# Stream tiles in another order, and the small transfers moved from SyncE's queue to those of ScalarE and GpSimd

## The chip, the cores and the metric

The kernel runs on 8 cores of one Trainium2 chip. Every core runs the same program on its own copy of the weights' stream and its own window of tokens; there is no exchange between cores. The metric is device time in microseconds of the slowest core.

## What is computed

One decoder layer on 256 tokens of width 1024: a Gated DeltaNet mixer and a Native Sparse Attention mixer side by side, merged through sigmoid gates, then a PEER layer that fetches 16 of 16,384 experts per token and head.

```python
h = rms_norm(x, norm_mix)
proj = h @ w_in
qkv, z, beta_in, a_in, q_n, kv_n, gate_n, merge = jnp.split(proj, _split_points(), axis=-1)
qkv = jax.nn.silu(causal_depthwise_conv(qkv, conv_w))
...
a_mat = jnp.where(strict, jnp.einsum('bhnid,bhnjd->bhnij', k_beta, k) * decay, 0.0)
tri = a_mat + jnp.eye(c, dtype=a_mat.dtype)
u = lax.linalg.triangular_solve(tri, v * beta[..., None], left_side=True, lower=True, unit_diagonal=True)
...
gate_a, gate_b = jnp.split(merge, 2, axis=-1)
mixed = (jax.nn.sigmoid(gate_a) * ya + jax.nn.sigmoid(gate_b) * yb).astype(x.dtype)
x = x + mixed @ w_out
x = x + peer_ffn(rms_norm(x, norm_ffn), w_query, sub_keys, expert_u, expert_v)
```

## The kernel before

The five engines run programs written out by hand, each in its own order, and meet at semaphores. Each core owns the last 32 of its 256 window tokens; the delta rule and the attention keys need all 256.

All weight matrices arrive as a **stream** of 78 tiles of 128 x 1024 floats (512 KB) in a ring of 18 slots (`NSLOT`, six late tiles lie elsewhere). SyncE issues them in order of number; from tile 18 on it waits until TensorE has used the tile that held the slot (`tiles_used`, `occupant`). The order is keys `T_K` (4 tiles), `T_NK` (4), `T_Q`, `T_NQ`, `T_CMP`, `T_Z` (4 each), half of the merge gates `T_MERGE` (8), values `T_V` (4), the other half `T_MERGE2` (8), then the output matrices and the PEER queries. `project` multiplies one tile with all 256 tokens (8 products of 128 x 256), `rows` takes four tiles with the core's own 32 tokens, ScalarE copies the result out (`rows_out`), `to_columns` turns it back on TensorE, and VectorE's `fold` stores it in `mg` (merge gates) or `zT`. There are four merge groups; before, two stand in the middle of TensorE's program (L594, L599) and two between the steps of the triangular inverse (L704, L742).

Between the tiles SyncE also carries small transfers, in place in its program, and each waits for its data there: after tile 17 the bias table goes out to `bias_scratch` and comes back as `BTrev` (L357 to L364); after tile 22 the **diagonal blocks** of the matrix `AT` (16 x 16, eight block rows) go out to `u_scratch` (`blocks_out`, four on SyncE, four on ScalarE, L367 and L971) and come back as `Ub` (L371); VectorE inverts them there in `Tb` (L1290 to L1314, `solved`); ScalarE writes `t_scratch` (L982); after tile 35 SyncE fetches the inverted blocks into `TT` (`blocks_in`, all eight, L372 to L377, `T16_in`). TensorE waits for `T16_in` at L642, turns `TT` (L647), and builds the whole inverse in levels of 32, 64 and 128, with value tiles (`v_tile`) between the steps. VectorE's program has, behind the inversion of the blocks, the query's convolution, the biases `BT` and `nq` (L1318 to L1330), for which TensorE's attention scores wait (L571 to L573).

At the end 32 indirect transfers of 1 MB each (L1642) fetch the chosen experts.

## Time and profile before

| | |
|---|---|
| median of 3 runs | 283.96 us (280.95 to 284.27) |
| the profiled execution's own time | 284.38 us |
| its span, slowest core (5) / fastest core (7) | 282.6 / 271.8 us |
| TensorE, VectorE, ScalarE, GpSimd busy | 69%, 51%, 25%, 19% of the span |
| stream and other tables on SyncE's queue | 43.96 MB |
| experts on GpSimd's queue | 33.87 MB |

Up to about 170 us the program is one long mixture of dependent steps on TensorE, VectorE and ScalarE beside the stream; behind that the expert fetches fill the DMA engines. In timeline rows the first number is the start, the second the length from the first of a group's start to its last end; the bracket tells how long the engine sat idle before and what ended it. In the profile a matrix product of 32-bit floats counts as two instructions, so `x64` are 32 products.

### The profile page before, as it was taken

Reading aid. Unit: us, or ns where it says so; the run is one execution under the profiler, and the core shown is the slowest. Engines: PE = TensorE matmul, PEld = TensorE weight load, DVE = VectorE, ACT = ScalarE, POOL = GpSimd, SP = SyncE. Lnnn points to the kernel's source line nnn. Section 1 sums busy time; section 2 is a strip of 40 time slices with the busy share of each in tenths; the row PEclk is TensorE's granted clock in tenths of the full one; section 3 lists DMA queues with packets and bytes.
Section 4 is the critical chain, followed back from the end, with each engine's and each line's share of the span. In section 5 each row is a group of like instructions: output and inputs, shape, how many; then the busy total and the mean of one; then the engine's idle time right before and its main releaser. Section 6 shows DMA issues by size and latency. Waiting matters only on the chain.

```text
span 282.6 us, 5589 instructions; the slowest of 8 cores (271.8 to 282.6 us)
## 1 busy us (share of the span) xinstructions
PE 195.2 (69%) x2303; PEld 141.7 (50%) x2303; DVE 145.3 (51%) x409; ACT 70.9 (25%) x185; POOL 54.2 (19%) x56
## 2 busy tenths in 40 slices
PE   8799998995859999989998888134302644333333
PEld 8678977873647999869996677000000100000000
DVE  2416555949903326353033327764798864454462
ACT  4412284212442354432031101150202110000003
POOL 3700000000001200000000012727400884454000
PEclk9999999999795799996569979755555555555555
DMA  6999985859979997984575971999999999999990
GB/s 186 299 308 333 331 305 191 243 176 366 314 179 369 341 299 235 313 232 148 174 274 180 294 293 19 331 292 324 341 341 351 333 351 337 350 346 346 343 360 19
DMA packets 22538, 78.88 MB, mean 279 GB/s; under 512 B 6557, under 2 KB 7589, under 8 KB 18544
## 3 DMA queue, kind: packets, MB, share of 16 engines
q1 hardware_dynamic: 15840, 43.96, 47.6%
q0 software_dynamic: 4912, 33.87, 34.9%
q10 hardware_dynamic: 1760, 0.69, 1.1%
q8 instruction: 18, 0.29, 0.5%
q14 instruction: 8, 0.07, 0.1%
HBM read 78.11 MB, written 0.40 MB: 278 GB/s over the span
## 4 chain that ended last, share of the span: by engine, by line
PE 42%; DMA 27%; DVE 15%; issue 10%; ACT 2%; POOL 2%; ACTq 0%; SPq 0%; DVEq 0%; POOLq 0%
PE ps L391 37%; DMA arena<-in_experts,arena 20%; DMA arena<-in_x 2%; DMA arena<-in_tokw 2%; DMA u_scratch<-arena 2%; POOL arena L1642 1%; DVE arena L1301 1%; PE ps L647 1%; PE ps L414 1%; DMA arena<-u_scratch 1%; PE ps L732 1%; DVE arena L1266 1%; DVE arena L1200 1%; DVE arena L1501 1%; DVE arena L1499 1%
## 5 line engine op out<-in xcount | busy, mean ns | idle before, releaser
L391 PE MATMUL ps<-arena 128*32 128x256 f32 (+9 forms) x628 | 76.5, 427 | 50.1 <-DVE arena L1567 42.0
L391 PEld LDWEIGHTS ps<-arena 128*32 128x32 f32 (+4 forms) x628 | 45.7, 167 | 77.5 <-DVE arena L1567 66.2
L391 PE MATMUL ps<-ring,arena 128*32 128x128 f32 (+3 forms) x960 | 41.1, 313 | 29.6 <-DVE arena L1567 16.7
L391 PEld LDWEIGHTS ps<-ring,arena 128*32 128x32 f32 (+1 forms) x960 | 29.9, 126 | 38.6 <-DVE arena L1567 20.2
L1582 DVE CUSTOM_DVE_ANT_0 arena<-arena 128x1024 f32<-128x1024 f32 x28 | 34.3, 1223 | 21.3 <-DMA arena<-in_experts,arena 21.3
L391 PE MATMUL ps<-arena,ring 128*128 128x256 f32 x192 | 43.7, 382 | 0.2 <-ACT arena L926 0.2
L1642 POOL DMA_INDIRECT arena<-in_experts,arena x28 | 36.2, 1292 | 36.0 <-PE ps L391 20.4
L391 PEld LDWEIGHTS ps<-arena,ring 128*128 128x128 f32 x192 | 35.9, 191 | 5.5 <-issue 0.5
L1134 ACT ACTIVATE arena<-arena 128x1 f32<-128x1 f32 x32 | 6.5, 203 | 69.6 <-DVE arena L1582 69.6
L1200 DVE SCALAR_TENSOR_TENSOR arena<-arena,small 128x256 f32<-128x256 f32 x24 | 11.6, 484 | 13.5 <-ACT arena L926 12.9
L894 ACT ACTIVATE arena<-ps 128x128 f32<-128x128 f32 (+1 forms) x17 | 4.8, 282 | 43.9 <-PE ps L391 43.9
L1567 DVE SCALAR_TENSOR_TENSOR arena<-cst,arena 128x32 f32<-128x32 f32 x32 | 8.1, 252 | 8.6 <-ACT arena L1134 8.6
L1623 POOL MEMSET xt<- 128x512 f32 x1 | 0.5, 525 | 57.3 <-PE ps L391 57.3
L1630 POOL COPY arena<-arena 128x1024 f32<-128x1024 f32 x1 | 1.2, 1165 | 51.5 <-DVE arena L1475 51.5
L1208 DVE SCALAR_TENSOR_TENSOR arena<-arena 128x256 f32<-128x256 f32 (+1 forms) x10 | 4.0, 398 | 7.4 <-ACT arena L1032 5.5
L1355 DVE COPY arena<-ps 128x128 f32<-128x128 f32 x5 | 1.4, 289 | 12.3 <-PE ps L414 12.3
L1642 POOL DMA_INDIRECT ring<-in_experts,arena x3 | 3.8, 1268 | 15.6 <-PE ps L391 15.1
L925 ACT ACTIVATE arena<-ps 128x256 f32<-128x256 f32 x8 | 3.1, 384 | 14.7 <-PE ps L391 14.7
L414 PE MATMUL ps<-cst,arena 128*128 128x128 f32 x18 | 6.0, 343 | 0.0
L1582 DVE CUSTOM_DVE_ANT_0 arena<-ring,arena 128x1024 f32<-128x1024 f32 x4 | 4.9, 1223 | 1.8 <-DMA ring<-in_experts,arena 1.7
L1176 DVE TENSOR_TENSOR arena<-ps,par 128x512 f32<-128x512 f32 x4 | 2.8, 689 | 4.8 <-PE ps L441 4.8
L414 PEld LDWEIGHTS ps<-cst,arena 128*128 128x128 f32 x18 | 2.5, 146 | 4.4 <-issue 3.3
(260 smaller groups left out, 223.6 us busy)
## 6 DMA issues: line engine op xcount, KB each, us to landing
ring<-in_stream SPq DMA_DIRECT2D x72, 512.0 KB, 9.6
arena<-in_stream SPq DMA_DIRECT2D x6, 512.0 KB, 8.5
arena<-in_tokw SPq DMA_DIRECT2D x2, 592.0 KB, 5.1
arena<-in_x SPq DMA_DIRECT2D x2, 512.0 KB, 5.0
arena<-in_experts,arena POOLq DMA_INDIRECT x28, 19.2
cst<-in_consts ACTq DMA_DIRECT2D x1, 281.0 KB, 9.5
arena<-bias_scratch SPq DMA_DIRECT2D x4, 64.0 KB, 2.1
msk<-in_masks POOLq DMA_DIRECT2D x1, 144.0 KB, 6.8
```

Source lines behind the costliest of these rows:

```text
L391: return pe.matmul(o, lhsT, rhs, start=start, stop=stop, skip_group_check=True)
L414: m = pe.transpose(bank(b, j * P, P), rowbuf[:, group % 2, j * P:(j + 1) * P], ident)
L647: m = pe.transpose(bank(g, q * P, P), TT[:, i, h0 + q, :], ident)
L732: m = pe.transpose(bank(2 * i, q * P, P), convv[:, q, i * P:(i + 1) * P], ident)
L894: act.activation(rowbuf[:, group % 2, 0:n], bank(b, 0, n), ACT.Copy, scale=scale)\
L925: act.activation(dst[:, n, TAPS - 1:], bank(b, 0, T), ACT.Copy)
L1134: act.activation(gelu[:, n:n + 1], dots[:, n:n + 1], ACT.Gelu_apprx_tanh).then_inc(sem("gelu_done"), 1)
L1200: m = stt(out=dst[:, n, :], in0=src[:, n, j:j + T], scalar=taps[:, w0 + TAPS * n + j:w0 + TAPS * n + j + 1], in1=dst[:, n, :], op0=ALU.mul ...
L1208: return stt(out=out, in0=half_tanh, scalar=1.0, in1=half, op0=ALU.add, op1=ALU.mult)
L1567: stt(out=La[:, n % 2, :], in0=own_of, scalar=gelu[:, n:n + 1], in1=gate_f[:, n:n + 1].broadcast_to([P, QN]), op0=ALU.mult, op1=ALU.mult)\
L1582: dve.tensor_tensor_reduce(prod, gslot[n % GSLOTS][:, 0:D], hrow, 1.0, 0.0, ALU.mult, ALU.add, dots[:, n:n + 1]).then_inc(sem("dots_done"), 1)
L1642: pool.indirect_dma_start(gslot[n % GSLOTS], None, experts, bass.IndirectOffsetOnAxis(ap=eidx[:, n:n + 1], axis=0))\
```

## The change

The stream's order is new: the keys lie at tiles 0, 1, 6 and 11, the first two merge groups at 2 to 5 and 7 to 10, the other two where the first two were, and the values behind them. So TensorE takes two merge groups between the key projections and none between the levels of the inverse; the value tiles there are cut in halves and stand at other steps.

SyncE's queue keeps the stream, the first half of x and the token weights (now without waits between them). The second half of x and the write of the bias table go to ScalarE's queue. GpSimd reads the bias table back, writes the even diagonal blocks, reads `Ub`, writes `t_scratch` and fetches the even inverted blocks; ScalarE writes the odd blocks and fetches the odd inverted ones.

```diff
@@ -37,16 +37,15 @@
 
 
 N_K, N_V, N_Q, N_NK, N_NQ, N_CMP, N_Z, N_MERGE, N_AB, N_OUT, N_WQ, N_SK = 4, 4, 4, 4, 4, 4, 4, 16, 8, 8, 16, 2
-T_K = 0
-T_NK = T_K + N_K
+T_K = (0, 1, 6, 11)
+T_MERGE = (2, 7, 32, 36)
+T_NK = 12
 T_Q = T_NK + N_NK
 T_NQ = T_Q + N_Q
 T_CMP = T_NQ + N_NQ
 T_Z = T_CMP + N_CMP
-T_MERGE = T_Z + N_Z
-T_V = T_MERGE + N_MERGE // 2
-T_MERGE2 = T_V + N_V
-T_B = T_MERGE2 + N_MERGE // 2
+T_V = T_MERGE[3] + N_MERGE // 4
+T_B = T_V + N_V
 T_A = T_B + N_AB // 2
 T_OUT = T_A + N_AB // 2
 T_WQ = T_OUT + N_OUT
...
 
-LATE = {T_OUT + j: NSLOT + j for j in range(4)}
+LATE = {T_WQ + j: NSLOT + j for j in range(4)}
...
 GROUP_COLS = 512
-G_Q, G_NQ, G_Z, G_MERGE, G_B, G_A, G_OUT, G_WQ = 0, 1, 2, 3, 7, 9, 11, 13
+G_MERGE = (0, 1, 5, 6)
+G_Q, G_NQ, G_Z, G_B, G_A, G_OUT, G_WQ = 2, 3, 4, 7, 9, 11, 13
...
             queue.dma_start(diagonal(u_scratch, b), AT[rows, :, :, rows].rearrange("r i h c -> r (i h) c"))\
-                 .then_inc(sem("U_out"), 16)
+                 .then_inc(sem("U_out" if b % 2 else "pool_blocks_moved"), 16)
...
             queue.dma_start(TT[rows, :, :, rows].rearrange("r i h c -> r (i h) c"), diagonal(t_scratch, b))\
-                 .then_inc(sem("T16_in"), 16)
+                 .then_inc(sem("T16_in" if b % 2 else "pool_blocks_moved"), 16)
...
         def _(sp):
-            for i in range(TT_):
-                sp.dma_start(xw[:, i, :], x[i * P:(i + 1) * P, :]).then_inc(sem(f"x{i}_in"), 16)
-
-
-            for first, ahead in ((4, "x0_in"), (0, "x1_in")):
-                sp.wait_ge(sem(ahead), 16)
+            sp.dma_start(xw[:, 0, :], x[0:P, :]).then_inc(sem("x0_in"), 16)
+
+
+            for first in (4, 0):
                 sp.dma_start(tokw_s[:, first:first + 4, :], tokw[:, first:first + 4, :]).then_inc(sem(f"tokw{first}_in"), 16)
...
-                    if n < T_WQ:
+                    if n < T_WQ + 4:
                         sp.wait_ge(sem("YTT_done"), 4)
                     else:
-                        sp.wait_ge(sem("tiles_used"), T_MERGE2 + 8)
...
                 sp.dma_start(slot(n), stream[n]).then_inc(sem(f"slot{place(n)}_in"), 16)
-                if n == NSLOT - 1:
-
-                    sp.wait_ge(sem("bias_read"), 1)
-                    sp.dma_start(bias_scratch, rr[0:H, :]).then_inc(sem("bias_out"), 16)
-                    sp.wait_ge(sem("bias_out"), 16)
-                    for m in range(HPG):
-                        src = bass.AP(bias_scratch.tensor, m * N_BIAS, [[1, QN], [HPG * N_BIAS, G], [1, T]])
-                        sp.dma_start(BTrev[QN * m:QN * m + QN], src).then_inc(sem("BTrev_in"), 16)
-                if n == NSLOT + T_NK:
-
-                    sp.wait_ge(sem("am_evac"), 4)
-                    for b in range(NBLK // 2):
-                        blocks_out(sp, b)
-                    sp.wait_ge(sem("U_out"), 16 * NBLK)
-                    sp.dma_start(Ub, u_scratch).then_inc(sem("U_in"), 16)
-                if n == NSLOT + T_CMP + 1:
-
-                    sp.wait_ge(sem("Tb_out"), 16)
-                    sp.wait_ge(sem("zeroed"), 2)
-                    for b in range(NBLK):
-                        blocks_in(sp, b)
...
-            project(3, T_K)
-            project(4, T_K + 1)
+            project(3, T_K[0])
+            project(4, T_K[1])
+            pe.wait_ge(sem("tok_evac"), 1)
+            rows(0, T_MERGE[0], own_h)
             pe.wait_ge(sem("consts_in"), 16)
             pe.wait_ge(sem("g_ready"), 1)
             for i in range(TT_):
                 mm(bank(7, 16 * i, 8), tri, gg[:, i, :], start=(i == 0))
                 mm(bank(7, 16 * i + 8, 8), ones, gg[:, i, :], start=False)
             mm(ps[0:QN, 7, 32:40], tri[:, P - QN:P], gg[:, TT_ - 1, :], start=False).then_inc(sem("gcl_done"), 1)
-            project(5, T_K + 2)
+            project(5, T_K[2])
...
+            project_part(6, T_K[3], 0, 4)
+            to_columns(1, G_MERGE[1])
+            project_part(6, T_K[3], 4, KT).then_inc(sem("tiles_used"), 1)
+
+
+            pe.wait_ge(sem("gates_fold"), 2)
             arrived(T_NK)
             for q in range(HP):
                 if q == HP - 1:
@@ -591,13 +576,13 @@
 
             pe.wait_ge(sem("cmp_ready"), 1)
             mm(bank(3, 0, 32), kcs, own_of).then_inc(sem("kcT_done"), 1)
-            rows(2, T_MERGE, own_h)
+            rows(2, T_MERGE[2], own_h)
             to_columns(4, G_Z)
             pe.wait_ge(sem("cmp_ready"), 2)
             mm(bank(1, 0, DH)[0:32], own_of, vraw).then_inc(sem("vfold_done"), 1)
...
-            def v_tile(n):
-
-                if n:
-                    pe.wait_ge(sem("proj_evac"), N_K + N_NK + n)
-                project(6, T_V + n)
-
-
-            pe.wait_ge(sem("T16_in"), 16 * NBLK)
+            def v_tile(n, k0=0, k1=KT):
+
+                if k0 == 0:
+                    if n:
+                        pe.wait_ge(sem("proj_evac"), N_K + N_NK + n)
+                    arrived(T_V + n)
+                m = project_part(6, T_V + n, k0, k1)
+                if k1 == KT:
+                    m.then_inc(sem("tiles_used"), 1)
+
+            v_tile(0)
+
+
+            pe.wait_ge(sem("T16_in"), 8 * NBLK)
+            pe.wait_ge(sem("pool_blocks_moved"), 16 * NBLK)
             for g in range(4):
                 i, h0 = g // 2, HP * (g % 2)
-                pe.wait_ge(*[(sem("am_evac"), 5), (sem("cmp_ready"), 4), (sem("gates_fold"), 2), (sem("am_evac"), 5)][g])
+                pe.wait_ge(*[(sem("am_evac"), 5), (sem("cmp_ready"), 4), (sem("gates_fold"), 4), (sem("am_evac"), 5)][g])
                 for q in range(HP):
                     m = pe.transpose(bank(g, q * P, P), TT[:, i, h0 + q, :], ident)
                 m.then_inc(sem("T_done"), 1)
-            v_tile(0)
+            pe.wait_ge(sem("pc_in"), 2)
+            probs_turned(0)
+            v_tile(1, 0, 4)
...
-            pe.wait_ge(sem("proj_evac"), N_K + N_NK + N_V)
-            rows(6, T_MERGE2, own_h)
...
-            to_columns(6, G_MERGE + 2)
...
-            pe.wait_ge(sem("gates_fold"), 4)
-            rows(6, T_MERGE2 + 4, own_h)
...
-            to_columns(6, G_MERGE + 3)
...
+            act.dma_start(xw[:, 1, :], x[P:T, :]).then_inc(sem("x1_in"), 16)
...
+            act.wait_ge(sem("bias_read"), 1)
+            act.dma_start(bias_scratch, rr[0:H, :]).then_inc(sem("bias_out"), 16)
...
-            for b in range(NBLK // 2, NBLK):
+            for b in range(1, NBLK, 2):
                 blocks_out(act, b)
...
-            act.wait_ge(sem("solved"), 1)
-            act.dma_start(t_scratch, Tb).then_inc(sem("Tb_out"), 16)
...
+            values_in(0)
+            act.wait_ge(sem("Tb_out"), 16)
+            act.wait_ge(sem("zeroed"), 2)
+            for b in range(1, NBLK, 2):
+                blocks_in(act, b)
             for g in range(4):
                 act.wait_ge(sem("T_done"), g + 1)
                 act.activation(Tm[:, g // 2, HP * (g % 2):][:, 0:HP], bank(g), ACT.Copy).then_inc(sem("T_ready"), 1)
-            values_in(0)
+            probs_out(0)
+            values_tanh(0)
             for g in range(4):
                 act.wait_ge(sem("Y_done"), g + 1)
...
+            pool.wait_ge(sem("bias_out"), 16)
+            for m in range(HPG):
+                src = bass.AP(bias_scratch.tensor, m * N_BIAS, [[1, QN], [HPG * N_BIAS, G], [1, T]])
+                pool.dma_start(BTrev[QN * m:QN * m + QN], src).then_inc(sem("BTrev_in"), 16)
...
+            pool.wait_ge(sem("am_evac"), 4)
+            for b in range(0, NBLK, 2):
+                blocks_out(pool, b)
+            pool.wait_ge(sem("U_out"), 8 * NBLK)
+            pool.wait_ge(sem("pool_blocks_moved"), 8 * NBLK)
+            pool.dma_start(Ub, u_scratch).then_inc(sem("U_in"), 16)
+            pool.wait_ge(sem("solved"), 1)
+            pool.dma_start(t_scratch, Tb).then_inc(sem("Tb_out"), 16)
+            pool.wait_ge(sem("Tb_out"), 16)
+            pool.wait_ge(sem("zeroed"), 2)
+            for b in range(0, NBLK, 2):
+                blocks_in(pool, b)
```

On ScalarE, around the first value tile and the diagonal blocks (names of semaphores behind `waits`), there stood before:

```order
L1021 ACTIVATE arena,small<-arena,small 128x15 [waits pc_in] x2
L1040 ACTIVATE arena<-ps 128x512 [waits T_done] x4
L925 ACTIVATE arena<-ps 128x256 [waits tiles_used]
L926 ACTIVATE arena<-ps,small 128x256
L1044 ACTIVATE arena<-ps 128x512 [waits Y_done] x4
```

and now:

```order
L1016 ACTIVATE arena,small<-arena,small 128x15 [waits pc_in] x2
L917 ACTIVATE arena<-ps 128x256 [waits tiles_used]
L918 ACTIVATE arena<-ps,small 128x256
L334 DMA arena<-t_scratch 16x16x16 [waits zeroed,Tb_out]
L334 DMA arena<-t_scratch 16x16x16 x3
L1040 ACTIVATE arena<-ps 128x512 [waits T_done] x4
```

The copy of the first value tile's product (L917 and L918, released by `tiles_used`) moved ahead, and the four fetches of odd blocks stand behind it.

On TensorE, at the same place in the program, there stood before:

```order
L391 MATMUL ps<-arena,xt 128x32 [waits qT2_in]
L391 MATMUL ps<-arena,xt 128x32 x7
L647 MATMUL ps<-cst,arena 128x128 [waits am_evac,T16_in]
L647 MATMUL ps<-cst,arena 128x128 x3
```

and now:

```order
L368 MATMUL ps<-arena,xt 128x32 [waits qT2_in]
L368 MATMUL ps<-arena,xt 128x32 x7
L368 MATMUL ps<-arena,ring 128x256 [waits slot4_in]
L368 MATMUL ps<-arena,ring 128x256 x7
L639 MATMUL ps<-cst,arena 128x128 [waits am_evac,pool_blocks_moved,T16_in]
L639 MATMUL ps<-cst,arena 128x128 x3
```

The whole first value tile (8 products of 128 x 256) moved ahead of the wait for the inverted blocks, which are now counted by two semaphores.

On TensorE, behind the first two key tiles, there stood before:

```order
L391 MATMUL ps<-small,cst 128x8 x4
L391 MATMUL ps<-small,cst 32x8
L391 MATMUL ps<-arena,ring 128x256 x8
L391 MATMUL ps<-cst,small 128x128 x16
L391 MATMUL ps<-arena,ring 128x256 x8
L504 MATMUL ps<-cst,arena 128x128 x6
```

and now:

```order
L368 MATMUL ps<-ring,arena 32x128 x32
L368 MATMUL ps<-small,cst 128x8 x4
L368 MATMUL ps<-small,cst 32x8
L368 MATMUL ps<-arena,ring 128x256 x8
L391 MATMUL ps<-cst,arena 128x128
L368 MATMUL ps<-cst,small 128x128 x16
L368 MATMUL ps<-ring,arena 32x128 x32
L368 MATMUL ps<-arena,ring 128x256 x4
L391 MATMUL ps<-cst,arena 128x128
L368 MATMUL ps<-arena,ring 128x256 x4
L489 MATMUL ps<-cst,arena 128x128 x6
```

Two merge groups (32 products of 32 x 128 and one transpose each) now stand ahead of the fourth key tile's end.

## Rows read from the trace of the kernel before

**Rows 1.** The page: the execution, the DMA engines in 40 slices, the chain's shares
```profile
span 282.6 us, 5589 instructions; the slowest of 8 cores (271.8 to 282.6 us)
...
DMA  6999985859979997984575971999999999999990
...
PE 42%; DMA 27%; DVE 15%; issue 10%; ACT 2%; POOL 2%; ACTq 0%; SPq 0%; DVEq 0%; POOLq 0%
```
**Rows 2.** Timeline of SyncE's issues: start, length, line, count
```profile
7.59 19.00 SPq L356 DMA_DIRECT2D ring<-in_stream  x18
...
43.64 1.74 SPq L364 DMA_DIRECT2D arena<-bias_scratch  x4
45.42 2.32 SPq L356 DMA_DIRECT2D ring<-in_stream  x5
51.90 2.67 SPq L329 DMA_DIRECT2D u_scratch<-arena  x4
...
58.83 8.53 SPq L356 DMA_DIRECT2D ring<-in_stream  x13
76.43 6.83 SPq L334 DMA_DIRECT2D arena<-t_scratch  x8
```
**Rows 3.** Chain that ended last, two pieces behind 53 us (start, length)
```profile
53.31 5.12 DMA u_scratch<-arena
58.45 2.29 DMA arena<-u_scratch
```
**Rows 4.** Timeline of TensorE, 9 to 39 us
```profile
9.29 2.10 PE L391 MATMUL ps<-arena 128*128 128x272 f32 x8 [0.61 <-DMA arena<-in_tokw]
...
13.04 2.10 PE L391 MATMUL ps<-arena 128*128 128x272 f32 x8 [1.21 <-DMA arena<-in_tokw]
...
35.25 3.62 PE L391 MATMUL ps<-arena,ring 128*128 128x256 f32 x16
```
**Rows 5.** Timeline of TensorE, 70 to 138 us
```profile
70.43 1.50 PE L391 MATMUL ps<-arena 64*128 64x256 f32 x8 [3.35 <-DVE arena L1330]
...
77.91 1.95 PE L391 MATMUL ps<-ring,arena 128*32 128x128 f32 x64
79.79 0.33 PE L414 MATMUL ps<-cst,arena 128*128 128x128 f32 x1
...
84.62 1.87 PE L391 MATMUL ps<-ring,arena 128*32 128x128 f32 x27 [3.18 <-issue]
...
91.36 3.65 PE L647 MATMUL ps<-cst,arena 128*128 128x128 f32 x16 [0.68 <-DVE arena L1373]
...
134.22 3.64 PE L391 MATMUL ps<-ring,arena 128*32 128x128 f32 x64
```
**Rows 6.** DMA issues: operation, count, KB each, median us from issue to landing
```profile
msk<-in_masks POOLq DMA_DIRECT2D x1, 144.0 KB, 6.8
arena<-in_xown POOLq DMA_DIRECT2D x1, 128.0 KB, 8.4
...
t_scratch<-arena ACTq DMA_DIRECT2D x1, 128.0 KB, 8.6
arena<-t_scratch SPq DMA_DIRECT2D x8, 16.0 KB, 5.1
```
**Rows 7.** Windows: length, PE, PEld, DVE, ACT, POOL busy, clock share, DMA share, GB/s
```profile
27.00:39.00 12.00, 12.00 (x79) 11.06 (x78) 6.47 (x21) 5.82 (x19) 0.58 (x2) 1.00 1.01 342
55.00:57.00 2.00, 2.00 (x11) 1.74 (x10) 1.99 (x4) 1.86 (x3) 0.00 (x0) 1.00 0.48 61
84.60:91.30 6.70, 6.06 (x57) 4.95 (x56) 2.01 (x13) 1.46 (x6) 0.49 (x2) 0.51 0.99 363
```
**Rows 8.** Timeline of ScalarE: the copies behind the first value tile
```profile
98.53 0.38 ACT L925 ACTIVATE arena<-ps 128x256 f32<-128x256 f32 x1 [2.89 <-PE ps L391]
98.81 0.47 ACT L926 ACTIVATE arena<-ps,small 128x256 f32<-128x256 f32 x1
```
**Rows 9.** DMA queues, window 50 to 60 us: packets, MB, share of 16 engines
```profile
q10 hardware_dynamic: 1088, 0.07, 7.5%
```

129 lines of the change are left out of this document (68 added, 61 removed).

## The prediction

> **What bounds the kernel now.** I read the page first. Its chain gives TensorE 42% of the span, DMA 27%, VectorE 15% [rows 1]. The slices of the DMA engines show two parts. From slice 26 on they are full to the end: the expert fetches, which start when the keys' scores are chosen and then run at the DMA engines' rate. So whatever moves the end of the first part moves the end of the kernel by as much, and nothing in this change touches the second part.
>
> In the first part the slices dip (5, 8, 5, 4), because SyncE stands still: it issues 5 tiles at 45.42, then waits with the stream's queue for the diagonal blocks (51.90), and issues no tile before 58.83; the same again for the fetch at 76.43 [rows 2]. A reader may take these dips for lost time. I then read TensorE's waits: behind 13.04 none is ended by a transfer of the stream. The waits that show are for the token weights (0.61 and 1.21) [rows 4], for VectorE behind the inverted blocks (3.35), and one of 3.18 that nothing shown ended [rows 5]. TensorE is busy from 13.04 until the last key tile ends at 38.87 [rows 4]. **A fuller stream therefore brings nothing by itself.** What the stream's pauses do give is idle DMA engines just where the chain goes through memory: `u_scratch` (last block issued at 53.31, landed 5.12 later) and `Ub` (2.29) [rows 3]. In 55 to 57 us the DMA engines move 61 GB/s, against 342 in 27 to 39 us [rows 7].
>
> **The change, part by part.**
>
> *Start.* x's second half on another queue and the token weights without waits can remove at most 0.61 + 1.21 = 1.8 us of TensorE's waits [rows 4]; x's first half now shares the engines with the second and may land later, which gives some back. I take -1.2 (bounds 0 and -1.8).
>
> *Two merge groups earlier.* Each is 32 products and one transpose: 1.95 + 0.33 = 2.3 at full clock [rows 5]. Both stand ahead of the end of the fourth key tile, in the stretch in which TensorE is never idle, and the chain to the diagonal blocks hangs on that tile. +4.6. The tiles are there in time: at 342 GB/s a tile takes 0.52 MB / 342 GB/s = 1.53 us [rows 7].
>
> *The same two groups gone later.* They stood between the levels of the inverse and behind them, where TensorE is busy too; one at full clock (1.95), one at half (3.64) [rows 5], with two transposes 6.3. -6.3.
>
> *The round trip of the blocks.* Before, issue at 51.90 [rows 2], landing of the last at 58.43, `Ub` at 60.74 [rows 3]: 6.5 + 2.3 = 8.8. Now SyncE never pauses. When the blocks go out (about 55 us), 13 tiles are used, so tiles up to number 30 may be issued; the bias table's write, queued behind the first 18 tiles, was in by 43.64 [rows 2], so they were too, and about 2 us sooner now that the start is denser, and at 1.53 us each some 27 are in. So four tiles are queued and two or three more come free while the blocks travel. Small transfers beside a running stream are dear: `t_scratch` (128 KB, issued behind the 13 tiles of 58.83) took 8.6, `xown` (128 KB, GpSimd's queue) 8.4, the masks (144 KB, GpSimd's queue) 6.8 [rows 6]. The last block is issued 53.31 - 51.90 = 1.4 after the first, and lands 8.6 later by the row that also writes to memory: 10.0 instead of 6.5, +3.5. For `Ub` I take the lower of the two loads on GpSimd's queue, 6.8 instead of 2.3, +4.5, since the ring has fewer tiles left to issue. **+8.0**; bounds 0 (as before) and +9.6 (8.4 for `Ub`). VectorE stands still for it, and with it the query's convolution, `BT` and `nq` queued behind, for which TensorE already waited 3.35 at 70.43 [rows 5]; so the delay passes on whole.
>
> The Trainium skill says the same in "DMA: Bandwidth & Descriptors", section "Issuing engines are not separate DMA queues": transfers of all issuing engines run on the same 16 DMA engines, and another issuer saves only the issuing time. By that rule the moves bring SyncE's 2.67 us of issuing and no more; the sum above doesn't use it.
>
> *The fetch of the inverted blocks.* Before, SyncE issued all eight at 76.43 to 83.26, landing in 5.1 [rows 2, 6]: in by 83.26 + 5.1 = 88.4, before TensorE asked at 91.36 [rows 5]. The even four stay hidden on GpSimd. The odd four are now on ScalarE **behind the copy of the first value tile**, and TensorE does that tile just ahead of its wait for the blocks. So the fetch starts only when TensorE has run out of work: copies 0.75 (98.53 to 99.28) [rows 8], 1.4 until the fourth is issued, 5.1 to land [rows 6]. **+7.3**, a wait that was not there, bounds 4.5 (landing in 2.3, as `Ub` [rows 3]) and 10.8 (8.6 [rows 6]). ScalarE's copies of `Tm` queue behind the issues, but TensorE's transposes come first anyway.
>
> *Clock.* Behind the idle of 3.18 the clock is at its lower level, 1.2 GHz (share 0.51) in 84.6 to 91.3 [rows 7], and the 16 transposes at 91.36 take 3.65, about twice what they take at 2.4 GHz [rows 5]: 6.06/2 + 3.65/2 = 4.9 us lost. TensorE now has two longer idles, 3.35 + 8.0 and 7.3. Part of what follows them was at the lower level before. I take +2, between 0 and 4.9.
>
> *At nothing:* the bias table on ScalarE and GpSimd, needed by TensorE only near 65 us; the late tiles' new names; the halved value tiles, whose products are the same and which TensorE did without waits before.
>
> **Sum.** -1.2 + 4.6 - 6.3 + 8.0 + 7.3 + 2 = +14.4. The profiled execution took 284.4 (span 282.6; the median of the three runs is 284.0), so 298.8, **299 us**, 5% slower. Its own range: 293 to 305.
>
> **Rivals.**
> *The round trip is as quick as before* (the ring has run dry when the blocks go out). For it: only tiles whose slot is free can be in the queue. Against it: the count above. X = 0 leaves +6.4: 291 us; with no clock loss 289. 16 in 100.
>
> *Not slower.* The idle of 3.18 at 84.62, which nothing shown ended, and its lower clock (4.9) may go away, as the engines' order and the stream's timing there are new [rows 5, 7]. With the quick round trip and without my clock term: -1.2 + 4.6 - 6.3 + 0 + 7.3 - 8.1 = -3.7, 281 us. It decides only if the round trip costs less than 3.7. 8 in 100.
>
> *The blocks wait their turn.* ScalarE's four blocks were 1088 packets, 68 on each of 16 engines [rows 9]. A tile is 128 rows of 4 KB, 8 per engine in 1.53 us, 0.19 each. If every small packet waits for one of the stream's: 64 x 0.19 = 12.2, then the 5.1 of before: 17.3 + 1.4 - 6.5 = +12.2 for the write, with `Ub` +16.7, 8.7 above my term: 307 us. Against it: that needs eight tiles in flight, and there are six or seven. 15 in 100. The Trainium skill, "DMA: Bandwidth & Descriptors", section "Queues, rings and completion order", has each DMA engine go round between its queues packet by packet; by that rule, the time is this rival's.
>
> **How the numbers follow.** The forecast has 55 in 100, the rivals 16, 8 and 15, and 6 are for what I don't see. A change of 2% (5.7 us, below 278.7 or above 290.1) is about what a measurement of this kernel can tell from none. Faster by over 2%: 3 of the 8 and 4 of the 6, 0.07. Within 2%: 5 of the 8, 7 of the 16, 2 of the 6, 0.14. Slower: 0.79. The range of 285 to 310 holds the forecast and both rivals above it and below it, and leaves out the third case and the tails.
>
> **What would show it.** Right: TensorE's transposes of `TT` idle about 7 us, released by a transfer from `t_scratch` (if by VectorE or ScalarE, that step is wrong); the idle ahead of the attention scores near 11 us instead of 3.35; the last key tile ends some 3 us later; blocks out and back take about 17 us instead of 8.8; the DMA slices show no dips before 60 us. Wrong: `Ub` landing in 2 to 3 us, or blocks landing in 5 (first rival); small transfers over 12 us (third); TensorE's idles behind 150 us or the fetch stage changed by more than 2 us would be causes that I have not named.

## The result, and the profile after

The changed kernel takes 303.75 us (median of 4, 302.89 to 306.32) against 282.58 us for the kernel before in the same comparison: ratio 1.073, 95% interval 1.062 to 1.083. It is slower by 7.3%, where 299 us and 5% were forecast. In some executions one die runs at a lower granted clock, and slower, whatever the kernel is: all ratios, and the times given for the experiments, leave these out. The profiled execution's slowest core is core 2, with a span of 302.0 us against 282.6. These lines of the page answer to [rows 1]:

```profile
span 302.0 us, 5591 instructions; the slowest of 8 cores (290.8 to 302.0 us)
...
DMA  6999999998966997006651993499999999999980
...
PE 38%; DMA 32%; DVE 15%; issue 9%; ACT 3%; POOL 2%; ACTq 1%; DVEq 0%; POOLq 0%
```

One slice is 7.55 us. The dips below 60 us are gone, since SyncE never stands still there for anything but a free place; one row holds the first 60 tiles of the stream (timeline of SyncE, for [rows 2]):

```profile
2.14 135.68 SPq L354 DMA_DIRECT2D ring<-in_stream  x60
```

But the DMA engines' share of the chain went up, from 27% to 32%, though they work more evenly. Then come slices with nothing at all (16 and 17, about 121 to 136 us): the ring has no free place and TensorE, which frees the places, is late. TensorE's timeline says where it became late (start, length, and in brackets the idle time ahead and what ended it; for [rows 4, 5]):

```profile
11.79 1.97 PE L418 MATMUL ps<-cst,arena 128*128 128x128 f32 x8 [5.17 <-DMA cst<-in_consts]
...
45.17 1.89 PE L368 MATMUL ps<-arena,ring 128*128 128x256 f32 x8
...
87.58 2.08 PE L368 MATMUL ps<-arena 64*128 64x256 f32 x8 [12.31 <-DVE arena L1327]
...
102.71 5.41 PE L368 MATMUL ps<-arena,ring 128*128 128x256 f32 x16
120.44 3.67 PE L639 MATMUL ps<-cst,arena 128*128 128x128 f32 x16 [12.33 <-DMA arena<-t_scratch]
```

Three waits are new or longer. The identity matrix is waited for at the start; no wait for token weights is left. The attention scores wait 12.31 us instead of 3.35. And the transposes of `TT`, ahead of which there were 0.68 us, wait 12.33 us for a transfer from `t_scratch`. The chain's two pieces for the solved blocks, GpSimd's issues of them, and the operations with their median time to landing (for [rows 3, 6]):

```profile
61.86 8.51 DMA u_scratch<-arena
...
70.65 7.32 DMA arena<-u_scratch
```
```profile
60.35 2.29 POOL L329 DMA_DIRECT2D u_scratch<-arena  x4 [20.92 <-DVE arena L1268]
70.65 0.59 POOL L1625 DMA_DIRECT2D arena<-u_scratch  x1 [8.01 <-DMA u_scratch<-arena]
```
```profile
arena<-u_scratch POOLq DMA_DIRECT2D x1, 128.0 KB, 7.3
t_scratch<-arena POOLq DMA_DIRECT2D x1, 128.0 KB, 5.0
...
u_scratch<-arena ACTq DMA_DIRECT2D x4, 16.0 KB, 6.1
u_scratch<-arena POOLq DMA_DIRECT2D x4, 16.0 KB, 5.1
arena<-t_scratch POOLq DMA_DIRECT2D x4, 16.0 KB, 3.9
arena<-t_scratch ACTq DMA_DIRECT2D x4, 16.0 KB, 10.1
```

The last row is the new wait. ScalarE issues its four fetches only behind the first value tile's copy (timeline of ScalarE), and then the DMA engines are full of the stream until it has run out of free places (windows: length, PE, PEld, DVE, ACT, POOL busy, clock share, DMA share, GB/s):

```profile
108.15 0.39 ACT L917 ACTIVATE arena<-ps 128x256 f32<-128x256 f32 x1 [5.03 <-PE ps L368]
108.22 0.31 ACTq L334 DMA_DIRECT2D arena<-t_scratch  x1
108.43 0.47 ACT L918 ACTIVATE arena<-ps,small 128x256 f32<-128x256 f32 x1
108.56 2.35 ACTq L334 DMA_DIRECT2D arena<-t_scratch  x3
```
```profile
108.00:112.00 4.00, 0.12 (x1) 0.00 (x0) 1.46 (x3) 0.75 (x2) 0.00 (x0) 0.81 0.99 336
112.00:116.00 4.00, 0.00 (x0) 0.00 (x0) 0.00 (x0) 0.00 (x0) 0.00 (x0) 0.50 1.00 348
116.00:120.00 4.00, 0.00 (x0) 0.00 (x0) 0.00 (x0) 0.00 (x0) 0.00 (x0) 0.50 0.66 202
```

Slowest cores differ from trace to trace, so from here on I use medians over the eight cores of a trace. "Keys" is the end of the last key tile, "blocks" is when ScalarE starts to issue its solved blocks, `Ub` when VectorE goes on with them, "scores" and `TT` when TensorE starts these (with its idle time just ahead), "experts" the first expert fetch. All in us.

| kernel | keys | blocks | `Ub` | scores (idle) | `TT` (idle) | experts | span |
|---|---|---|---|---|---|---|---|
| before | 40.1 | 53.3 | 63.8 | 73.4 (3.9) | 91.8 (0.7) | 168.3 | 277.8 |
| after | 48.0 | 61.2 | 76.9 | 86.5 (9.8) | 120.2 (11.8) | 188.6 | 299.2 |
| e1 identity first | 49.6 | 62.8 | 75.6 | 85.2 (6.1) | 119.9 (9.2) | 188.6 | 301.9 |
| e2 fetch asked for earlier | 47.8 | 61.0 | 79.8 | 89.4 (12.4) | 122.2 (13.9) | 190.4 | 301.8 |
| e3 stream pauses | 48.2 | 61.4 | 68.4 | 79.1 (0.4) | 123.3 (18.7) | 190.9 | 301.6 |
| e4 start alone | 43.9 | 57.1 | 64.7 | 74.3 (2.3) | 93.9 (0.7) | 169.7 | 281.9 |
| e5 all on GpSimd | 47.6 | 60.8 | 78.9 | 88.5 (12.6) | 107.6 (0) | 172.8 | 285.5 |
| e6 two on ScalarE | 48.1 | 61.3 | 79.6 | 89.2 (12.3) | 120.1 (11.5) | 186.9 | 298.0 |
| e7 e5, old start | 45.1 | 58.2 | 84.6 | 94.2 (20.2) | 112.9 (0) | 178.2 | 289.5 |
| e8 two pauses | 44.7 | 57.9 | 69.3 | 78.9 (4.1) | 110.3 (0) | 179.7 | 289.9 |
| e9 order only | 45.8 | 59.0 | 79.2 | 88.8 (13.8) | 110.7 (0) | 179.1 | 291.4 |
| e10 queues only | 43.4 | 56.6 | 66.8 | 76.4 (4.2) | 111.4 (16.0) | 186.9 | 298.4 |
| e11 GpSimd, held back | 47.2 | 60.4 | 77.4 | 87.0 (11.2) | 116.0 (9.1) | 185.0 | 295.4 |
| e12 e5 with e3's pause | 47.4 | 60.6 | 67.7 | 78.7 (0.4) | 105.4 (0) | 171.6 | 282.3 |

From its first two rows the loss of 21.4 us is laid out. The keys end 7.9 later. The blocks' trip (blocks to `Ub`) takes 15.7 instead of 10.5, +5.2. The idle time ahead of `TT` is 11.1 longer. The rest from scores to experts is 94.9 - 0.7 = 94.2 before and 102.1 - 11.8 = 90.3 after, -3.9. Behind the first expert fetch it is 109.5 and 110.6, +1.1. Together 7.9 + 5.2 + 11.1 - 3.9 + 1.1 = 21.4.

These are single traces, and the trip varies most: from 7.4 to 13.6 us over the cores before, from 11.9 to 17.9 after. Up to the end of the trip e2, e5, e6 and e11 run what the changed kernel runs, and the table has 17.0 to 18.8 us for them. So +5.2 is at the low end of what the change does there, and a difference of 2 or 3 us between two trips in the table says little.

### The profile page after: what moved, and what is told of

Read it like the earlier page. It is cut to its first block, busy times and chain, and to the rows that moved or that the text cites. A ratio compares the mean times of both kernels' runs of the same rounds, so it can differ in the third digit from the quotient of the medians.

```text
span 302.0 us, 5591 instructions; the slowest of 8 cores (290.8 to 302.0 us)
## 1 busy us (share of the span) xinstructions
PE 190.1 (63%) x2303; PEld 136.3 (45%) x2303; DVE 144.9 (48%) x409; ACT 70.4 (23%) x185; POOL 61.9 (20%) x70
## 4 chain that ended last, share of the span: by engine, by line
PE 38%; DMA 32%; DVE 15%; issue 9%; ACT 3%; POOL 2%; ACTq 1%; DVEq 0%; POOLq 0%
PE ps L368 33%; DMA arena<-in_experts,arena 20%; DMA cst<-in_consts 3%; DMA arena<-t_scratch 3%; DMA u_scratch<-arena 3%; DMA arena<-u_scratch 2%; DVE arena L1303 1%; POOL arena L1653 1%; PE ps L639 1%; DVE arena L1196 1%; PE ps L418 1%; PE ps L391 1%; ACTq L329 1%; DVE arena L1268 1%; ACTq L334 1%
## 5 line engine op out<-in xcount | busy, mean ns | idle before, releaser
L368 PE MATMUL ps<-arena 128*32 128x256 f32 (+9 forms) x628 | 74.0, 429 | 60.1 <-DVE arena L1562 43.9
L368 PEld LDWEIGHTS ps<-arena 128*32 128x32 f32 (+4 forms) x628 | 43.2, 163 | 88.7 <-DVE arena L1562 68.1
L368 PE MATMUL ps<-ring,arena 128*32 128x128 f32 (+3 forms) x960 | 37.2, 296 | 26.2 <-DVE arena L1562 17.6
L368 PE MATMUL ps<-arena,ring 128*128 128x256 f32 x192 | 46.4, 395 | 0.2 <-ACT arena L918 0.2
L368 PEld LDWEIGHTS ps<-ring,arena 128*32 128x32 f32 (+1 forms) x960 | 27.4, 119 | 34.6 <-DVE arena L1562 21.1
L1207 DVE SCALAR_TENSOR_TENSOR arena<-arena 128x256 f32<-128x256 f32 (+1 forms) x10 | 4.0, 398 | 18.8 <-ACT arena L1027 16.8
L639 PE MATMUL ps<-cst,arena 128*128 128x128 f32 x16 | 3.7, 421 | 12.3 <-DMA arena<-t_scratch 12.3
L639 PEld LDWEIGHTS ps<-cst,arena 128*128 128x128 f32 x16 | 3.3, 224 | 12.7 <-DMA arena<-t_scratch 12.7
L917 ACT ACTIVATE arena<-ps 128x256 f32<-128x256 f32 x8 | 3.1, 385 | 19.9 <-PE ps L368 19.9
L329 POOL DMA_DIRECT2D u_scratch<-arena x4 | 2.3, 577 | 20.9 <-DVE arena L1268 20.9
L418 PE MATMUL ps<-cst,arena 128*128 128x128 f32 x16 | 3.2, 350 | 5.2 <-DMA cst<-in_consts 5.2
L1294 DVE TENSOR_SCALAR arena<-arena 128x8 f32<-128x8 f32 x1 | 0.2, 176 | 12.8 <-DMA arena<-u_scratch 12.8
```

Of the source, the lines that this page charges most:

```text
L329: queue.dma_start(diagonal(u_scratch, b), AT[rows, :, :, rows].rearrange("r i h c -> r (i h) c"))\
L368: return pe.matmul(o, lhsT, rhs, start=start, stop=stop, skip_group_check=True)
L418: m = pe.transpose(bank(4 + 2 * i + first // 4, j * P, P), xn[:, i, k * P:(k + 1) * P], ident)
L639: m = pe.transpose(bank(g, q * P, P), TT[:, i, h0 + q, :], ident)
L917: act.activation(dst[:, n, TAPS - 1:], bank(b, 0, T), ACT.Copy)
L1207: return stt(out=out, in0=half_tanh, scalar=1.0, in1=half, op0=ALU.add, op1=ALU.mult)
```

## The experiments

Kernels of one comparison ran on one chip beside the kernel before; ratios are to that. e1, e2, e3, e5, e6, e11 and e12 edit the changed kernel, e4 and e10 the kernel before; e7 and e8 edit e5, and e9 the changed kernel.

**e1: the identity ahead of x's second half.**

```
+            act.dma_start(cst[:, 0:P], consts[:, 0:P]).then_inc(sem("ident_in"), 16)
             act.dma_start(xw[:, 1, :], x[P:T, :]).then_inc(sem("x1_in"), 16)
-            act.dma_start(cst[:, 0:P], consts[:, 0:P]).then_inc(sem("ident_in"), 16)
```

> The changed kernel with one difference: on ScalarE's queue the second half of x stands behind the identity and the parameters, not ahead of them. Theory (the start): in the changed kernel the first transposes wait for the identity until 11.1 to 11.9 us on all cores, against 7.0 to 9.0 before, and the last key tile ends 7.9 later (median of cores), of which the merge groups are 4.6 and the start 3.1. Then the first transposes start near 8 to 9 and the whole becomes about 3 us faster than the changed kernel's 303.8: near 301. Rival (the density of the start): x's first half is late because it shares the DMA engines with the second half and the token weights, whatever stands first on ScalarE's queue; then the first transposes stay near 11 and the time near 304.

305.36 us, ratio 1.073 (1.069 to 1.078). The wait for the identity is gone, and 5 us of another are there (TensorE of its slowest core):

```profile
7.62 1.04 PE L418 MATMUL ps<-cst,arena 128*128 128x128 f32 x8
8.49 0.61 PE L368 MATMUL ps<-arena 128*128 128x128 f32 x4
14.31 3.56 PE L368 MATMUL ps<-arena 128*128 128x272 f32 x8 [5.21 <-DVE arena L1172]
```

L1172 works on x, whose second half is now the late one; the keys end even later. So the order in ScalarE's queue chooses which load is late, and removes nothing. Of the two expectations each had half: the wait for the identity went, and the time stayed.

**e2: ScalarE asks for its blocks ahead of the value tile's copy.**

```
-            values_in(0)
             act.wait_ge(sem("Tb_out"), 16)
             act.wait_ge(sem("zeroed"), 2)
             for b in range(1, NBLK, 2):
                 blocks_in(act, b)
+            values_in(0)
```

> The changed kernel with one difference: ScalarE issues its four fetches of inverted blocks ahead of the copy of the first value tile, not behind it. Theory (a new wait made by ScalarE's order): TensorE's idle ahead of the transposes of TT, 7.9 to 15.1 us in the changed kernel, goes to 0 on all cores, since the blocks are in before TensorE asks; the time falls by 9 to 13 us, to 291 to 295. Rival (the fetch is slow because the stream runs, wherever it is issued): it is issued some 17 us sooner but takes longer beside a full stream, so that an idle of several us stays; 296 to 301.

306.85 us, ratio 1.077 (1.071 to 1.083): no gain, where both expectations had one. The edit was weaker than meant: on the slowest cores ScalarE reached the issue only at 104.3 instead of 108.2, as its exponentials stand ahead. The fetches then took 12.8 to 14.0 us (median of the four, by core) instead of 5.8 to 11.8. What was gained in asking was lost in landing.

**e3: SyncE stops the stream for the solved blocks.**

```
+                if n == 28:
+                    sp.wait_ge(sem("U_in"), 16)
```

> The changed kernel with one difference: SyncE waits ahead of tile 28 of the stream until the blocks' way out and back has ended (U_in), so that the stream is not running while they travel, as it was before the change. Theory (contention with the stream): from the issue of the diagonal blocks to their return 10.5 us before (median of cores), 15.7 in the changed kernel; with the pause 9 to 11, and the time falls by 4 to 7 us, to 297 to 300. Rival (GpSimd's queue is slow by itself, the stream has no part): the trip stays at 15 to 16 and the time near 304, or above it where the tiles come late.

307.58 us, ratio 1.080 (1.073 to 1.086). The trip is 7.0 instead of 15.7 us, for with 44 GB/s in 61 to 69 us (windows) the four blocks land in 2.3 (GpSimd's timeline shows the wait of 2.10, which was 8.01):

```profile
61.00:69.00 8.00, 8.00 (x39) 6.74 (x39) 5.85 (x13) 2.19 (x4) 2.87 (x5) 1.00 0.28 44
```
```profile
66.31 0.58 POOL L1627 DMA_DIRECT2D arena<-u_scratch  x1 [2.10 <-DMA u_scratch<-arena]
```
```profile
126.11 3.67 PE L641 MATMUL ps<-cst,arena 128*128 128x128 f32 x16 [18.97 <-DMA arena<-t_scratch]
```

The scores start 7.4 sooner, and nearly all of it goes into the next wait: 18.7 instead of 11.8 ahead of `TT`. On seven of the cores TensorE also waits 1.5 to 3.5 us for stream tiles on the way there, a wait that shows nowhere in the changed kernel. Held back, the stream is still running at full rate when ScalarE asks (337 GB/s in 104 to 110 us). The time missed both expectations (297 to 300, and near 304 only for a trip that stays long). A repair of one wait is worth nothing while the one behind it has no fixed end.

**e4: the change's start put into the kernel before.**

```
-                sp.wait_ge(sem(ahead), 16)
...
+            act.dma_start(xw[:, 1, :], x[P:T, :]).then_inc(sem("x1_in"), 16)
```

> The kernel before with only the start of the changed one: x's second half first on ScalarE's queue, the token weights on SyncE's without waits. All else as before. Theory (the start alone costs): the first transposes wait for the identity until about 11 us and the last key tile ends about 3 us later than before (40.1, median of cores); the time rises by 2 to 4 us, to 285 to 287. Rival (what my prediction said): the token weights' waits of 0.6 and 1.2 go and nothing else changes; 281 to 283.

287.75 us, ratio 1.011 (1.004 to 1.017); 285 to 287 was expected. The keys end 3.8 later. So the start costs about 3 to 4 us where it is paid, and 1% in the end, as the trip happened to be shorter behind it (7.6 us, keys to blocks unchanged).

**e5: all eight fetches of inverted blocks on GpSimd.**

```
-            act.wait_ge(sem("Tb_out"), 16)
-            act.wait_ge(sem("zeroed"), 2)
-            for b in range(1, NBLK, 2):
-                blocks_in(act, b)
...
-            for b in range(0, NBLK, 2):
+            for b in range(NBLK):
                 blocks_in(pool, b)
```

> The changed kernel with one difference: all eight fetches of inverted blocks stand on GpSimd's queue, right behind the write of t_scratch, and none on ScalarE's. Theory (packets take turns): when GpSimd issues, near 91 us, the stream has run dry, since TensorE has freed no slot for ten us; so 128 packets per DMA engine pass in some 5 to 8 us and are in before TensorE asks near 104. Its idle of 8 to 15 goes to 0 to 1 on all cores and the ratio to the kernel before falls from 1.073 by 0.03 to 0.045, to 1.03 to 1.045. Rival (the wait only hides another one: tile, copy or VectorE): TensorE's idle at the transposes of TT stays above 5 us under another name, and the ratio above 1.055.

290.56 us, ratio 1.020 (1.012 to 1.029), better than the 1.03 to 1.045 expected. No wait is left ahead of `TT`, on core 2 just so:

```profile
100.45 3.72 PE L368 MATMUL ps<-arena,ring 128*128 128x256 f32 x16
104.59 1.97 PE L639 MATMUL ps<-cst,arena 128*128 128x128 f32 x16 [0.42 <-DMA arena<-t_scratch]
```

The transposes run at the upper clock on all eight cores, 1.91 to 1.97 us, where `after` has 3.66 to 3.68. The value tile ahead of them (3.72 here, 5.41 on core 2 of `after`) is another matter. On cores 3, 4 and 6 of e5 TensorE had stood still for 2.0 to 4.1 us shortly before it, and it took 6.3 to 6.4. The slowest core, 6:

```profile
104.27 1.44 PE L368 MATMUL ps<-ring,arena 128*32 128x128 f32 x30 [4.06 <-issue]
...
109.83 6.29 PE L368 MATMUL ps<-arena,ring 128*128 128x256 f32 x16
115.96 1.91 PE L639 MATMUL ps<-cst,arena 128*128 128x128 f32 x16
```

This single edit takes back about 5 of the 7 points. GpSimd's fetches were issued near 91 us, with the stream at 77 to 239 GB/s in 91 to 98 us (by core), and landed in 2.2 to 7.7.

**e6: two blocks on ScalarE, six on GpSimd.**

```
-            for b in range(1, NBLK, 2):
+            for b in (1, 3):
                 blocks_in(act, b)
...
-            for b in range(0, NBLK, 2):
+            for b in (0, 2, 4, 6, 5, 7):
                 blocks_in(pool, b)
```

> The changed kernel with one difference: of the four fetches that stand on ScalarE behind the first value tile's copy two remain there, the other two go to GpSimd's queue with the even blocks. Theory (packets take turns with the stream's, one for one): the wait is as long as ScalarE's queue has packets per DMA engine, 32 instead of 64, so at 0.19 us a turn 6 us instead of 12; TensorE's idle at the transposes of TT falls from about 12 (median of cores) to 5 to 8. Rival (a small transfer beside a full stream takes a fixed 8 to 13 us, whatever it carries): the idle falls by the issue time of two transfers at most, to 10 to 11.

304.06 us, ratio 1.073 (1.064 to 1.082). The wait is 11.5, as with four, and where 5 to 8 was expected. Half the packets landed in 9.1 to 10.9 us. So the wait isn't so much per packet.

**e7: e5, with x and the token weights as in the kernel before.**

```
...
-            for first in (4, 0):
+            for first, ahead in ((4, "x0_in"), (0, "x1_in")):
+                sp.wait_ge(sem(ahead), 16)
...
-            act.dma_start(xw[:, 1, :], x[P:T, :]).then_inc(sem("x1_in"), 16)
```

> As the run with all eight fetches on GpSimd's queue, and besides the start of the kernel before: both halves of x on SyncE's queue, each half of the token weights behind a half of x. Theory (the dense start costs 3 to 4 us): the last key tile ends near 44.7 (40.1 before plus two merge groups of 2.3) instead of 48.0, and the time is 3 to 4 us below the run with the dense start. Rival (absorbed further on, as in the run with the identity first): less than 1 us.

295.26 us, ratio 1.038 (1.031 to 1.046): slower than e5, although the keys end 2.5 sooner; neither expectation had that. The trip now takes 26.4 us, in a stream at 315 GB/s. The four blocks of each queue are asked for in the same 3 us, and they land at very different times (DMA view of core 1, 57 to 78 us; the queues' rows are packets, MB, share):

```profile
q1 hardware_dynamic: 1769, 6.45, 96.3%
q10 hardware_dynamic: 1088, 0.07, 3.5%
q0 software_dynamic: 128, 0.07, 1.1%
...
u_scratch<-arena ACTq DMA_DIRECT2D x4, 16.0 KB, 12.5
u_scratch<-arena POOLq DMA_DIRECT2D x4, 16.0 KB, 5.9
```

The same 64 KB are 1088 packets on ScalarE's queue (q10) and 128 on GpSimd's (q0). On all eight cores ScalarE's take 10.9 to 13.1 us and GpSimd's 5.7 to 6.2. With the stream stopped (e3) both take 1.8 to 2.5. The number of packets alone doesn't make the difference: in the changed kernel ScalarE's queue had the same 1088, and its blocks landed in 4.7 to 7.3, GpSimd's in 4.4 to 5.4.

**e8: e5 with the old start and two pauses of the stream.**

```
+                if n == 28:
+                    sp.wait_ge(sem("U_in"), 16)
+                if n == 36:
+                    sp.wait_ge(sem("T16_in"), 8 * NBLK)
+                    sp.wait_ge(sem("pool_blocks_moved"), 16 * NBLK)
```

> As the run with all eight fetches on GpSimd's queue and the start of the kernel before, and besides SyncE waits ahead of tile 28 until the blocks have come back (U_in) and ahead of tile 36 until the inverted blocks are in. So only the order of the stream and of TensorE's work and the queues of the small transfers differ from the kernel before. Theory (the slowdown is the start, the contended trip and the contended fetch, and nothing else): trip 7 us as in the run with one pause, no idle at the transposes of TT above 1 us, and a time between 4 below and 2 above the kernel before, ratio 0.985 to 1.007. Rival (the new order of the stream costs by itself, since two merge groups stand ahead of the keys' chain): ratio 1.01 to 1.03.

294.82 us, ratio 1.040 (1.029 to 1.050), above both expectations. The trip, 7 us in e3, is 8.7 to 12.4 here (by core). The scores start at 78.9, but then the second pause holds back tiles that TensorE needs ahead of the inverted blocks, 5.9 to 10.3 us of waiting on the eight cores (core 7):

```profile
99.06 2.25 PE L375 MATMUL ps<-ring,arena 128*32 128x128 f32 x32 [9.73 <-DMA ring<-in_stream]
```

The pause stood in the wrong place; that is my edit's fault, and says nothing against pausing as such.

**e9: the change's order, with every small transfer back where it was.**

```
+                if n == NSLOT + T_NK:
+                    sp.wait_ge(sem("am_evac"), 4)
+                    for b in range(NBLK // 2):
+                        blocks_out(sp, b)
+                    sp.wait_ge(sem("U_out"), 16 * NBLK)
+                    sp.dma_start(Ub, u_scratch).then_inc(sem("U_in"), 16)
...
+                if n == NSLOT + T_CMP + 1:
...
+                        blocks_in(sp, b)
```

> The change's order of the stream and of TensorE's work, with every small transfer back where the kernel before has it: x, the token weights behind their waits, the bias table, half of the solved blocks and the fetch of all inverted blocks in SyncE's queue, the store of the inverted blocks on ScalarE. Theory (the new places in the queues made most of the loss: the start 3 us, the blocks' trip some 5, the wait for the fetch 12; the order itself only moves 4.6 us of merge work ahead and gives 8.1 back): identity in at 8.2 us, end of the key tiles at 44.5 to 46, blocks' trip 8 to 11 us, the inverted blocks' fetch no wait or under 2 us, because value tile 0 covers it and SyncE stops the stream for it; 279 to 284 us, ratio 0.98 to 1.00 to the kernel before. Rival (the denser order itself is the loss, because SyncE's waits for the small transfers now stop a stream that TensorE waits for): ring waits of 3 to 10 us appear in front of the stream's tiles, 290 to 297 us, ratio 1.02 to 1.05.

296.75 us, ratio 1.046 (1.041 to 1.050). The time is near the rival's, but neither theory had the mechanism. No wait for a ring tile shows, and none ahead of `TT`, but the trip took 20.2 us, and 18.2 to 22.6 by core (SyncE of core 5, then TensorE of core 3; the traced execution was the longest of the four, 300.91 us):

```profile
47.06 6.92 SPq L356 DMA_DIRECT2D ring<-in_stream  x13
56.35 7.72 SPq L329 DMA_DIRECT2D u_scratch<-arena  x4
72.41 0.34 SPq L371 DMA_DIRECT2D arena<-u_scratch  x1
```
```profile
88.25 2.08 PE L391 MATMUL ps<-arena 64*128 64x256 f32 x8 [13.86 <-DVE arena L1344]
```

Before, SyncE issued 5 tiles ahead of the blocks [rows 2]. With key and merge tiles mixed and `T_NK` at 12, the same formula puts the blocks behind 13, in their own queue. So in the kernel before the short trip came, as I read it, from the place in the stream's order, too; the new order with the blocks again behind 5 tiles was not run.

**e10: the kernel before, with only the queues changed.** All moves of transfers of the change, its order left out.

```
-                    for b in range(NBLK):
-                        blocks_in(sp, b)
...
+            for b in range(1, NBLK, 2):
+                blocks_in(act, b)
...
+            for b in range(0, NBLK, 2):
+                blocks_in(pool, b)
```

> The kernel before in its own order, with only the queues changed as the change has them: x's second half on ScalarE, the token weights without their waits, bias table on ScalarE and GpSimd, solved blocks half on ScalarE and half on GpSimd, the store of the inverted blocks on GpSimd, their fetch half on ScalarE and half on GpSimd; the stream is never stopped for a small transfer. Theory (the queues made the loss): identity in at 11.5 us, key tiles end at 43 to 45 (40 before), trip 14 to 18 us, and the inverted blocks' fetch, here without a value tile in front, ends only when the stream stops for want of free places, so that TensorE waits 12 to 18 us for it; 303 to 310 us, ratio 1.065 to 1.09. Rival (the order made the loss): 284 to 291 us, ratio 1.00 to 1.02, with the start's 3 us and a fetch of under 5 us.

303.58 us, ratio 1.068 (1.063 to 1.072). Time and wait came as the theory has them, keys too; the trip did not: 10.2 us, as in the kernel before. TensorE of the slowest core:

```profile
113.56 3.39 PE L625 MATMUL ps<-cst,arena 128*128 128x128 f32 x16 [12.80 <-DMA arena<-t_scratch]
```

So the queues alone make nearly the whole loss, and e9, with every transfer back in its old queue, still more than half of it. The two don't add up to the 7.3% of both.

**e11: the odd four on GpSimd, but held back to ScalarE's time.** This takes queue and time of issue apart, which e5 had changed together.

```
-            act.wait_ge(sem("Tb_out"), 16)
-            act.wait_ge(sem("zeroed"), 2)
-            for b in range(1, NBLK, 2):
-                blocks_in(act, b)
...
             for b in range(0, NBLK, 2):
                 blocks_in(pool, b)
+            pool.wait_ge(sem("tiles_used"), T_V + 1)
+            for b in range(1, NBLK, 2):
+                blocks_in(pool, b)
```

> The changed kernel with the four fetches of inverted blocks that ScalarE issued at 108.6 us given to GpSimd's queue, but held back there until TensorE has finished value tile 0, which is what ScalarE's queue had kept them behind; so queue and time of issue, which changed together in the run with all on GpSimd, are taken apart. Theory (time of issue: whoever asks for 16 KB in 64-byte pieces at 108 us asks while SyncE's stream is at 330 GB/s, and gets it only when that stream has run dry, as in all eight cores of the changed kernel, where the stream's last full microsecond is 113 to 117 and TensorE goes on at 117 to 121): the late four take 9 to 13 us, TensorE waits 8 to 14 us, 302 to 306 us, ratio 1.065 to 1.08. Rival (ScalarE's queue itself is the slow one, GpSimd's is served beside the stream): the late four land in 2 to 5 us, TensorE waits 3 to 6 us, 295 to 299 us, ratio 1.035 to 1.05.

299.19 and 301.31 us in two executions, 1.065 to the kernel before (from the medians; no interval). GpSimd's and TensorE's timelines of the slowest core:

```profile
112.18 2.22 POOL L334 DMA_DIRECT2D arena<-t_scratch  x4 [19.56 <-PE ps L368]
```
```profile
120.90 3.68 PE L639 MATMUL ps<-cst,arena 128*128 128x128 f32 x16 [9.01 <-DMA arena<-t_scratch]
```

The late four land in 6.0 to 7.0 us on all cores, between the two theories, and TensorE waits 9.1. So of the wait of 11.8 (7.9 to 15.1 by core), some 9 come with the late issue, whoever issues, and the other 3 may be ScalarE's queue; each side is one trace. My theory's reason, that a fetch lands only when the stream has run dry, is not general: on five of the cores (0, 3, 4, 6, 7) TensorE went on while the DMA engines still moved over 240 GB/s, and in e6 on three (0, 4, 7).

**e12: both repairs**, e5 with e3's pause ahead of tile 28; the diff is to e5.

```
+                if n == 28:
+                    sp.wait_ge(sem("U_in"), 16)
```

> The changed kernel with both repairs that worked alone and no other: all fetches of inverted blocks on GpSimd, and SyncE waiting ahead of stream tile 28 until the solved blocks are in. Theory (the two waits are independent, and the second gave the first's gain back only because of ScalarE's late fetch): trip of the solved blocks 7 to 9 us, attention scores at 79 to 80 us, no wait in front of the transposes of the inverted blocks, which start at 98 to 101 us; 282 to 287 us, ratio 0.99 to 1.01 to the kernel before. Rival (the stream is the bound of this stretch: what the pause holds back, TensorE waits for later as ring tiles, as in the run with two pauses): a wait of 3 to 10 us for stream tiles before those transposes or in the value tiles, 289 to 294 us, ratio 1.015 to 1.035.

288.45 us, ratio 1.022 (1.016 to 1.029), the rival's range, and no better than e5's 1.020. The scores start 9.8 sooner than in e5, `TT` only 2.2. Between them TensorE waits for ring tiles, 2.0 to 4.8 us on the eight cores, and the first value tile takes 5.4 to 6.6 on all of them, where four cores of e5 had 3.72 (slowest core; the granted clock was 0.50 in 95 to 100 us):

```profile
90.62 1.15 PE L370 MATMUL ps<-ring,arena 128*32 128x128 f32 x16 [1.94 <-DMA ring<-in_stream]
...
98.25 6.61 PE L370 MATMUL ps<-arena,ring 128*128 128x256 f32 x16
```
```profile
95.00:100.00 5.00, 5.00 (x30) 4.34 (x30) 2.74 (x13) 1.18 (x5) 1.55 (x3) 0.50 1.02 366
```

What the pause holds back is wanted a little later. None of the versions beats the kernel before.

## Why the prediction came out as it did

The direction and the two large mechanisms were those forecast. Against the medians of the table the start is off by +4.5, the fetch by +3.8, what lies behind the first expert fetch by +1.1, the clock's term by +0.4 and the round trip by -2.8: together 7.0, from 14.4 to 21.4. So it took some luck that the time still fell within the range: one error has the other sign, and the forecast started from 284.4 us, where the kernel before took 282.58 in this comparison.

- **What bounds it, and that only the first part moves**: right. Behind the first expert fetch the time changed by 1.1 us, within the 2 allowed. "A fuller stream brings nothing by itself" fits every run, as none with a fuller stream was faster. But there was little to spare: as soon as the stream was paused in the new order (e3, e8, e12), TensorE waited for tiles.
- **Start, -1.2**: wrong. The two waits for token weights did go, but the keys end 7.9 later, of which 4.6 are merge work, so about +3.3. The step that failed is that x's second half on another queue could at most give something back of 1.8 us. It was put ahead of the identity, which ScalarE's queue carries, and I hadn't named what is queued behind it: 5.17 us of wait. e1 showed that turning the two round helps nothing; e4, e7 and e10 put the start at 2.5 to 3.8 us at the keys. The token weights by the pages of the slowest cores, before and then after (the last number is the median time to landing):

```profile
arena<-in_tokw SPq DMA_DIRECT2D x2, 592.0 KB, 5.1
```
```profile
arena<-in_tokw SPq DMA_DIRECT2D x2, 592.0 KB, 10.6
```

The small load with the identity took 10.5 us instead of 4.2. So without SyncE's waits x, weights and identity land together, and late. Which of the two moves, x's half or the missing waits, does how much was not tried.
- **Two merge groups earlier, +4.6; the same later, -6.3**: consistent with the sums, and not tried alone. The rest of the stretch from scores to experts is -3.9, that is -6.3 and +2.4.
- **Clock, +2**: the 2.4 left over agree in size, and only in size. The transposes of `TT` ran at the lower level after, 3.67, but they had done so before as well (3.65; 3.3 to 3.65 on seven of the eight cores), so nothing was lost there. The first value tile went from 3.70 to 5.41, at a granted clock of 0.63 in 102.7 to 106.4 us; that is 1.7. But it runs ahead of the wait for `TT`, so this wait can't have caused it. The rest of the 2.4 isn't traced.
- **Round trip, +8.0**: right in kind. By the slowest cores it was nearly so, first issue at 60.35 and `Ub` at 77.97, 17.6 instead of 8.8; by the table's medians it is +5.2, and by the median of the eight cores' own trips, 9.4 and 15.8, +6.4. With the 17.0 to 18.8 of e2, e5, e6 and e11 against the table's 10.5 it would be +6.5 to +8.3, around the forecast. `Ub` took 7.3 where I had 6.8. e3 showed its cause: without the stream beside it, the trip is 7.0. The idle time ahead of the scores, forecast near 11, was 9.8 (12.31 on core 2), and 11.2 to 12.6 in those four runs.
- **Fetch behind the value tile, +7.3**: the mechanism was right, at the place named and released as named; the size was not. It was 11.1. The term that was mis-sized is the landing, for which I took 5.1, the row of a fetch for which SyncE had held the stream back (no tile issued from 67.36 to 83.26 us [rows 2]). It measured 10.1 on core 2, and more than the 8.6 of my bound on five of the eight cores (5.8 to 11.8). I had counted the stream's tiles beside the solved blocks, and not here. e11 gives some 9 of the wait to the late issue and leaves 3 for the queue.
- **The rivals.** "As quick as before" fell with the trip of 15.7. "Not slower" fell: the idle of 3.18 shrank (0.64 is left on core 2, 2.1 to 2.9 on cores 0, 1 and 4), but the trip cost more than the 3.7 that this rival allows. "The blocks wait their turn" had the trip at 8.7 above my term; in the changed kernel it isn't there, yet in e7 it nearly is. There 1769 stream packets in 21 us make 84 per us, and 12.5 us of waiting 1053, about as many as the 1088 small packets. In e6 (core 2) 1047 stream packets in 105 to 119 us make at least 75 per us, and 10.2 us of waiting some 760 for 544 small ones, so a fixed turn of one for one does not hold.

The Trainium skill, "DMA: Bandwidth & Descriptors", section "Queues, rings and completion order", has the DMA engines go round between queues by packets. By that rule, if the profile's packets are the packets of that section, GpSimd's 128 should pass sooner than ScalarE's 1088, and e7 agrees (5.9 against 12.5 us); by the same rule two fetches should wait half as long as four, and e6 does not agree (10.2 against 10.1 us, core 2 of each). Why, stays open.

The other rule cited from the Trainium skill, "DMA: Bandwidth & Descriptors", section "Issuing engines are not separate DMA queues", has the transfers of all issuing engines share the DMA engines. It fits that nothing was gained by the moves. But issuer and time did change the landing, from 2 to 13 us for the same 64 KB.
